# Hybrid decoder layer on eight cores: the first phase's ScalarE, VectorE and GpSimd work in another order and on other engines, and a constant bound subtracted in the softmax

### What does this kernel compute?

```python
h = rmsnorm(x, norm1_g) * (1.0 + sc1) + sh1
q, k, v, xr, gr = jnp.split(h @ w_in, [...], axis=-1)
q = rmsnorm(q.reshape(B, S, 8, 64), q_norm_g)        # per head
k = rmsnorm(k.reshape(B, S, 8, 64), k_norm_g)
attn = moba_attention(q, k, v)    # top 3 past blocks of 256 by q . mean(k of the block), plus the own block;
                                  # p = softmax(q . k / 8 over the chosen keys); p @ v
xr = causal_dwconv(xr, lru_conv_w, lru_conv_b)       # four taps
r, i = sigmoid(xr @ w_a + b_a), sigmoid(xr @ w_x + b_x)      # block diagonal
log_a = -8 * r * softplus(-lam); a = exp(log_a)
u = sqrt(-expm1(2 * log_a)) * (i * xr)               # then h_t = a_t h_(t-1) + u_t
lru = scan(a, u) * gelu(gr)
mix = concat([rmsnorm(lru), rmsnorm(attn)])
x = x + g1 * (mix @ w_out)
# then the channel sub-layer: norm, up-projection, three-tap conv, SiLU gate, down-projection
```

### Which lines change?

- ScalarE: the squares of the rows (`stats`) are taken two iterations ahead, among the tanh work at the end of an iteration; `rstd` stands at the start of the next; the root's Ln and Exp are put apart, behind the first and the third K square.
- The scaled rows (`norm`) are written by GpSimd and no longer by ScalarE, at the start of an iteration.
- The convolution's last tap with its bias is computed by VectorE from XR; ScalarE only copies the X bank to XR.
- GpSimd takes the block means (`means`) ahead of the casts to bfloat16 and no longer behind them.
- In the preparation, SMX = -8 max |gq gk| is computed; phase 2 adds it as the Exp's bias.

```diff
-            emptied = {... "X": (xt_ok, 4), ...}
+            emptied = {... "X": (xr_ok, 4), ...}
...
+                    d.need(d.put(e.tensor_tensor(out=GQR[:], in0=GQR[:], in1=GKR[:], op=ALU.mult)))
+                    d.need(d.put(e.tensor_reduce(out=SMX[:], in_=GQR[:], axis=AX.X, op=ALU.max, apply_absolute_value=True)))
+                    d.put(e.tensor_scalar(out=SMX[:], in0=SMX[:], scalar1=-8.0, scalar2=None, op0=ALU.mult))
...
 # ScalarE
-                        e.activation(out=XC[:, c, :], in_=bank("X", p, c)[:], func=AF.Identity, scale=CW[:, c, 3:4], bias=CB[:, c:c + 1]).then_inc(xt_ok, 1)
...
                     for p in range(NP):
-                        if p >= 1:
-                            root(p - 1)
-                        stats(p + 1, 0)
+                        rstd(p + 1)
                         ksquare(p, 0)
-                        stats(p + 1, 1)
+                        n = root_ln(p - 1)
                         ksquare(p, 1)
                         kln(p, 0)
-                        stats(p + 1, 2)
                         kexp(p, 0)
                         ksquare(p, 2)
+                        root_exp(n)
                         kln(p, 1)
-                        stats(p + 1, 3)
                         kexp(p, 1)
                         ksquare(p, 3)
                         kln(p, 2)
-                        rstd(p + 1)
...
-                        norm(p + 1, 0)    # likewise 1, 2, 3, among the Q and X work
...
                         aexp(p, 3)
+                        stats(p + 2, 0)
+                        stats(p + 2, 1)
                         gsquare(p, 0)
                         itanh(p, 0)
                         itanh(p, 1)
+                        stats(p + 2, 2)
                         gtanh(p, 0)
                         gsquare(p, 1)
                         itanh(p, 2)
                         itanh(p, 3)
+                        stats(p + 2, 3)
                         gtanh(p, 1)
...
 # VectorE, conv2
-                        for j in (2, 1, 0):
+                        for j in (3, 2, 1, 0):
+                                if j == 3:
+                                    last[c] = d.put(e.tensor_scalar(out=XC[:, c, :], in0=XR[:, c, 3:515], scalar1=CW[:, c, 3:4], scalar2=CB[:, c:c + 1], op0=ALU.mult, op1=ALU.add))
+                                    continue
...
 # GpSimd
+                    def norm(p, t):
+                        e.tensor_scalar(out=HN[:, t, :], in0=X[p % 2][:, t, :], scalar1=ST[p % 2][:, 8 + t:9 + t], scalar2=None, op0=ALU.mult).then_inc(hn_ok, 1)
...
                     for p in range(NP):
                         keep_halo(p)
+                        norm(p + 1, 0)    # likewise 1, 2, 3
+                        means(p)
                         to_bf16(p, 0)
                         to_bf16(p, 1)
                         scaled(p - 1, 256)
                         to_bf16(p, 2)
                         to_bf16(p, 3)
-                        means(p)
                         for c in range(4):
                             asquare(p, c)
...
 # phase 2, ScalarE
-                        e.activation(out=PP[n % 5][:, 0:w], in_=SB[n % 4][:, 0:w], func=AF.Exp, scale=0.125).then_inc(p_ok, 1)
+                        e.activation(out=PP[n % 5][:, 0:w], in_=SB[n % 4][:, 0:w], func=AF.Exp, scale=0.125, bias=SMX[:, 0:1]).then_inc(p_ok, 1)
```

More of the change, by code:

```diff
@@ L61, in build @@
     gk = din("gk", [128, 1])
+    gqr = din("gqr", [128, 64])
+    gkr = din("gkr", [128, 64])
     cw = din("cw", [128, 4, 4])
@@ L105, in build @@
         IDB = sbT("IDB", [128, 128], BF16); TRI = sbT("TRI", [128, 128], BF16); MKH = sbT("MKH", [128, 63], BF16)
-        FLG = sbT("FLG", [128, 1])
+        FLG = sbT("FLG", [128, 1]); SMX = sbT("SMX", [128, 1])
         CT = sbT("CT", [128, 8]); N2G = sbT("N2G", [128, 8]); MIXG = sbT("MIXG", [128, 8])
@@ L134, in build @@
             WAF = sb("WAF", [128, 4, 128]); WXF = sb("WXF", [128, 4, 128])
+            GQR = sb("GQR", [128, 64]); GKR = sb("GKR", [128, 64])
             PS0 = [ps("PS0_%d" % i, [128, 512]) for i in range(2)]
@@ L138, in build @@
                       (CW, cw), (CB, cb), (GQ, gq), (GK, gk), (FLG, flag), (PBT, pastb),
-                      (TRI, tri), (MKH, mkh), (N2G, n2g), (MIXG, mixg))
+                      (TRI, tri), (MKH, mkh), (N2G, n2g), (MIXG, mixg), (GQR, gqr), (GKR, gkr))
             const_in = sem("const_in")
@@ L303, in build @@
                      ("G", 0), ("I", 0), ("I", 1), ("G", 1), ("I", 2), ("I", 3)]
-            emptied = {"K": (kt_ok, 4), "Q": (qt_ok, 2), "X": (xt_ok, 4), "V": (v_ev, 4), "R": (r_ev, 4), "I": (i_ev, 4), "G": (g_ev, 2)}
+            emptied = {"K": (kt_ok, 4), "Q": (qt_ok, 2), "X": (xr_ok, 4), "V": (v_ev, 4), "R": (r_ev, 4), "I": (i_ev, 4), "G": (g_ev, 2)}
             def slot(kind, p, c):
@@ L534, in rstd @@
                         e.activation(out=ST[p % 2][:, 8:12], in_=ST[p % 2][:, 4:8], func=AF.Exp, scale=-0.5).then_inc(st_ok, 1)
-                    def norm(p, t):
-                        if t == 0:
-                            e.wait_ge(st_ok, p + 1)
-                            if p >= 1:
-                                e.wait_ge(tr_ok, 4 * p)
-                        e.activation(out=HN[:, t, :], in_=X[p % 2][:, t, :], func=AF.Copy, scale=ST[p % 2][:, 8 + t:9 + t]).then_inc(hn_ok, 1)
                     def ksquare(p, c):
@@ L580, in xevac @@
                             e.wait_ge(xl_ok, p)
-                            e.wait_ge(ix_ok, p)
                         e.activation(out=XR[:, c, 3:515], in_=bank("X", p, c)[:], func=AF.Copy).then_inc(xr_ok, 1)
-                        e.activation(out=XC[:, c, :], in_=bank("X", p, c)[:], func=AF.Identity, scale=CW[:, c, 3:4], bias=CB[:, c:c + 1]).then_inc(xt_ok, 1)
                     def vevac(p, t):
@@ L607, in itanh, with root_ln, root_exp @@
                         e.activation(out=I[:, c, :], in_=bank("I", p, c)[:], func=AF.Tanh, scale=0.5, bias=HBX[:, c:c + 1]).then_inc(i_ev, 1)
-                    def root(p):
+                    def root_ln(p):
                         e.wait_ge(a2_ok, 4 * p + 4)
-                        a.need(a.put(e.activation(out=R[:], in_=R[:], func=AF.Ln, scale=-0.25, bias=0.25)))
+                        return a.put(e.activation(out=R[:], in_=R[:], func=AF.Ln, scale=-0.25, bias=0.25))
+                    def root_exp(n):
+                        a.need(n)
                         e.activation(out=R[:], in_=R[:], func=AF.Exp, scale=0.5).then_inc(om_ok, 1)
@@ L641, in _ @@
                     for t in range(4):
-                        norm(0, t)
+                        stats(1, t)
                     for p in range(NP):
-                        nxt = p + 1 < NP
+                        if p + 1 < NP:
+                            rstd(p + 1)
+                        ksquare(p, 0)
                         if p >= 1:
-                            root(p - 1)
-                        if nxt:
-                            stats(p + 1, 0)
-                        ksquare(p, 0)
-                        if nxt:
-                            stats(p + 1, 1)
+                            n = root_ln(p - 1)
                         ksquare(p, 1)
                         kln(p, 0)
-                        if nxt:
-                            stats(p + 1, 2)
                         kexp(p, 0)
                         ksquare(p, 2)
+                        if p >= 1:
+                            root_exp(n)
                         kln(p, 1)
-                        if nxt:
-                            stats(p + 1, 3)
                         kexp(p, 1)
@@ L668, in _ @@
                         kln(p, 3)
-                        if nxt:
-                            norm(p + 1, 0)
                         kexp(p, 3)
@@ L673, in _ @@
                         qln(p, 0)
-                        if nxt:
-                            norm(p + 1, 1)
                         qexp(p, 0)
@@ L678, in _ @@
                         qln(p, 1)
+                        qexp(p, 1)
+                        xevac(p, 1)
                         if p >= 1:
                             ysquare(p - 1, 256)
[L681 to L684, removed]
                         xevac(p, 2)
-                        if nxt:
-                            norm(p + 1, 3)
                         if p >= 1:
@@ L702, in _ @@
                         aexp(p, 3)
+                        if p + 2 < NP:
+                            stats(p + 2, 0)
+                            stats(p + 2, 1)
                         gsquare(p, 0)
@@ L709, in _ @@
                         itanh(p, 3)
+                        if p + 2 < NP:
+                            stats(p + 2, 3)
                         gtanh(p, 1)
-                    root(NP - 1)
+                    root_exp(root_ln(NP - 1))
                     e.wait_ge(q_mm, 2 * NP + 1)
@@ L763, in conv2 @@
                         last = {}
-                        for j in (2, 1, 0):
```

(26 more changed lines are left out.)

### Where does the old version spend its time?

One profiled execution on the slowest core, in us unless ns is written; L12 is line 12 of the kernel. 1 busy time (PEld: TensorE's weight loads), 2 busy tenths in 40 slices (PEclk: granted clock), 3 DMA queues, 4 the chain that ended last, 5 costly groups with the idle time before them and its releaser, 6 DMA issues. The chain is left out here.

```text
span 3435.2 us, 81502 instructions; the slowest of 8 cores (3421.8 to 3435.2 us)
## 1 busy us (share of the span) xinstructions
PE 2919.2 (85%) x26151; PEld 1793.3 (52%) x26151; DVE 1624.1 (47%) x3842; ACT 2380.5 (69%) x4503; POOL 623.9 (18%) x830
## 2 busy tenths in 40 slices
PE   3576767676755999999999999979999999999998
PEld 1233333343333565665655556546666666666665
DVE  1366666666661222313112102246666666666665
ACT  0586877777754989989899999935554555545554
POOL 0113132323231010100111100012222222222222
PEclk8698888888886999999999999989999999999999
DMA  8312121212106141332425203111111111111100
GB/s 249 109 56 79 56 79 56 79 59 76 34 28 120 48 100 40 95 70 94 108 71 137 44 9 109 50 63 35 35 36 52 50 35 35 35 53 50 35 14 26
DMA packets 154612, 223.98 MB, mean 65 GB/s; under 512 B 11232, under 2 KB 118368, under 8 KB 152864
## 3 DMA queue, kind: packets, MB, share of 16 engines
q1 hardware_dynamic: 149856, 210.32, 21.0%
q0 software_dynamic: 4352, 8.46, 1.0%
HBM read 166.18 MB, written 52.58 MB: 64 GB/s over the span
## 5 line engine op out<-in xcount | busy, mean ns | idle before, releaser
L1190 ACT ACTIVATE PP<-SB 128x512 bf16<-128x512 f32 (+1 forms) x2208 | 1088.5, 762 | 62.7 <-PE SB L1133 42.3
L1531 ACT ACTIVATE ACC<-PU,FCB,FCW 128x256 f32<-128x256 f32 x704 | 394.8, 563 | 566.4 <-PE PU L1440 564.6
L1440 PE MATMUL PU<-HT,WUP 128*128 128x258 bf16 x5632 | 731.1, 274 | 45.9 <-DVE ACC L1614 37.5
L1440 PEld LDWEIGHTS PU<-HT,WUP 128*128 128x128 bf16 x5632 | 533.9, 98 | 259.0 <-issue 113.4
L1163 PEld LDWEIGHTS OB<-HEAD,PP 128*128 128x128 bf16 x8576 | 452.9, 99 | 348.3 <-issue 307.4
L1163 PE MATMUL OB<-HEAD,PP 128*128 128x65 bf16 x8576 | 629.8, 195 | 0.5 <-ACT PP L1190 0.2
L1133 PE MATMUL SB<-HEAD 96*128 96x256 bf16 x2048 | 567.5, 277 | 0.0
L1132 PE MATMUL SB<-HEAD 96*128 96x256 bf16 x2048 | 566.5, 277 | 0.4
L1609 DVE SCALAR_TENSOR_TENSOR ACC<-PU,FCW,ACC 128x256 f32<-128x256 f32 x704 | 336.4, 482 | 399.2 <-ACT ACC L1531 399.1
L1685 POOL TENSOR_TENSOR ACTT<-ACC 128x256 bf16<-128x256 f32 x352 | 256.4, 729 | 901.4 <-ACT ACC L1535 901.4
L1215 DVE RECIPROCAL RD<-OB 128x2 f32<-128x2 f32 x128 | 21.8, 170 | 794.4 <-PE OB L1163 690.5
(11 more groups left out here) (199 smaller groups left out, 3396.8 us busy)
## 6 DMA issues: line engine op xcount, KB each, us to landing
X<-xs SPq DMA_DIRECT2D x16, 2048.0 KB, 9.4
STG<-w_up SPq DMA_DIRECT2D x22, 1024.0 KB, 5.3
STG<-w_ada SPq DMA_DIRECT2D x16, 1024.0 KB, 7.6
XD<-xs SPq DMA_DIRECT2D x16, 1024.0 KB, 5.1
out<-XD SPq DMA_DIRECT2D x16, 1024.0 KB, 5.0
STG<-w_down SPq DMA_DIRECT2D x11, 1024.0 KB, 5.1
WIS<-w_in SPq DMA_DIRECT2D x8, 1280.0 KB, 14.6
WAS<-w_ada SPq DMA_DIRECT2D x4, 2048.0 KB, 14.7
```

Source lines behind the costliest of these rows:

```text
L1190: e.activation(out=PP[n % 5][:, 0:w], in_=SB[n % 4][:, 0:w], func=AF.Exp, scale=0.125).then_inc(p_ok, 1)
L1440: ins = e.matmul(PU[n % 3][:, 0:258], lhsT=WUP[:, kc, lo:lo + 128], rhs=HT3[q % 2][:, kc, :], start=kc == 0, stop=kc == 7)
L1531: e.activation(out=ACC[k % 3][:, half, :], in_=PU[n % 3][:, 0:256], func=AF.Identity, scale=FCW[:, mm, 0:1], bias=FCB[:, mm:mm + 1]).then_ ...
```

### How fast was the old version?

| what | value |
| --- | --- |
| time, median of three runs | 3438.76 us (3437.65 to 3494.32) |
| the profiled execution, its time and its span | 3436.75 us, 3435.2 us |
| stretch 300 to 1000 us (phase 1): busy PE, DVE, ACT, POOL | 499.3, 445.3, 525.8, 195.2 us of 700 |
| granted TensorE clock there | 0.88 |
| stretch 1130 to 2300 us (phase 2): busy PE, ACT | 1103.5, 1061.2 us of 1170 |
| stretch 2300 to 3435 us (phase 3): busy PE | 1081.4 us of 1135 |
| one iteration of phase 1 (the LRN product at 598.43 us, and again at 655.36 us) | 56.9 us |

### What was predicted before the run?

Waits between engines were taken to set phase 1's length. About 3 us and 1.8 us gained made about 4.8 us an iteration, times 15 is 72 us, so 3367 us, range 3318 to 3412.

### Faster or slower?

The kernel now needs 3.9% more time.

The changed kernel takes 3571.6 us (median of four, 3570.4 to 3573.8), against 3438.2 us before: a ratio of 1.0393 with a 95% interval of 1.0372 to 1.0413, so 3.9% slower, where 2.1% faster was forecast.

What follows compares the result with a forecast made beforehand.

Steps and rivals of the forecast that it cites:

- the bias of the softmax's Exp, read from a tile: Phase 2: the bias replaces a constant operand of an instruction that runs anyway, so phases 2 and 3 keep their times.
- The wait for the block means: Phase 1: TensorE's scores wait 5.5 us an iteration for the means; that wait goes, about 3 us gained.
- The start of an iteration: Phase 1, up to the convolution's end: 0.4 to 4 us an iteration gained, of which 1.8 us was taken.
- The convolution's last tap on VectorE: Phase 1: VectorE takes four more taps an iteration, of about 0.42 us each.
- The root: Phase 1: its Exp comes some 3 us later, before VectorE norms the first keys; from there VectorE's own chain binds.
- The block means, moved beside VectorE's work: Phase 1: means on GpSimd beside the scans and convolution bring more slowing of VectorE; no separate size given.
- The row scaling on GpSimd: Phase 1: ScalarE's scaled rows, 4 x 1.15 us, leave the chain; GpSimd gets some 7 us more work an iteration.
- The way to the other side that the prediction named: Phase 1: GpSimd stretches VectorE nearly all the time, 2 us an iteration lost, about 3470 us; slower had chance 0.06.

### Why was the prediction wrong?

**The main cause: the bias of the softmax's Exp, read from a tile.** The prediction said that the bias "replaces a constant operand of an instruction that runs anyway", so that the attention phase keeps its time. That step failed. With its bias read from a [128, 1] tile each Exp of that phase took about 85 ns more of ScalarE's time, and there are 2208 of them on an engine that had 63 us of idle time before them in 1151 us. Their busy time rose from 1088.5 to 1275.6 us and the phase from 1150.6 to 1329.6 us, +179 us. With the bias taken out and all else kept, the kernel took 3401.8 us; with the bias as an immediate (a number in the instruction itself) 3400.5 us; with zeros in the tile 3573.4 us; and with the bias alone put into the kernel before, the phase took 1317.1 us. So it is the operand, not its values and not the new order of the first phase.

The trace of the kernel before had the price, in its first phase. These are ScalarE's groups by line there, 300 to 1000 us (busy us, mean ns), all 128x512 from PSUM:

```profile
L562 ACT ACTIVATE SQR<-PN 128x512 f32<-128x512 f32 x50 | 29.7, 595 | 0.5 <-PE PN L401 0.4
...
L582 ACT ACTIVATE XR<-RING 128x512 f32<-128x512 f32 x52 | 30.6, 589 | 0.2 <-PE RING L376 0.2
...
L583 ACT ACTIVATE XC<-RING,CB,CW 128x512 f32<-128x512 f32 x52 | 40.6, 780 | 0.0
...
L607 ACT ACTIVATE I<-RING,HBX 128x512 f32<-128x512 f32 x48 | 31.5, 685 | 5.0 <-PE RING L414 5.0
```

The names behind the arrow are the tiles read. The Ln of L562 has a bias that isn't zero, but an immediate: 595 ns. With one [128, 1] tile (HBX) it is 685 ns, with two (CB and CW) 780 ns: some 95 ns for each. (The four functions differ; that the operand makes the difference, the runs with the Exp show.) 2208 x 95 ns is 210 us; ScalarE's busy time rose by 187 us, of which 179 us reached the end. Why an Exp in a row of Exps pays 85 ns and not 95 no run shows. The Trainium skill says the same in "ScalarE: Activation LUTs", section "What ACT_TABLE_LOAD costs": each [128, 1] pointer operand adds about 93 ns. The traces agree (685 - 589 = 96 ns, and 581 - 490 = 91 ns for the shortest Exp).

**The wait for the block means, and the end of an iteration of the first phase: right.** The prediction gave about 3 us an iteration for TensorE's scores no longer waiting for GpSimd's block means, with the row squares put into ScalarE's idle time. That wait, 71.2 us between 300 and 1150 us, is gone. From the end of the convolution to ScalarE's next table load, with which an iteration begins, the kernel before took 19.4 us and the changed one 16.4 us, in the mean over 13 iterations: 3.0 us gained. No run put the means back alone, so that they are what gained it is argued from the wait and not shown.

**The start of an iteration: the mechanism right, its size wrong.** Forecast were 1.8 us gained from that table load up to the end of the convolution; it took 36.9 us before and 37.4 us after, so 0.5 us were lost. An iteration gained 2.5 us (56.37 to 53.84 us) and not 4.8, and 15 x 2.5 us are 38 us: phase 1 gained 39 us and not 72. What the 1.8 us had too small or left out:

- The convolution's last tap on VectorE was priced at 0.42 us, by a product of the same size, and took 0.784 us in the mean, four times an iteration. With the taps back on ScalarE (and no bias) phase 1 ended 31.5 us earlier.
- The root, ScalarE's Ln and Exp by which VectorE multiplies before it norms the keys, comes some 3 us later, as was foreseen: VectorE's wait for it went from 2.4 to 5.6 us an iteration. With the Exp directly behind its Ln (and no bias), 28 us came back.
- The block means, moved beside VectorE's work, lengthened VectorE's 128x4 copy of the scan's state from 0.16 to 1.39 us in each of 15 iterations; the prediction foresaw that they hold up VectorE and gave it no price.

The row scaling on GpSimd was taken at some 7 us an iteration; it took some 12.4 us in 7 iterations, in which the root's product beside it took some 0.8 us more, and some 14 us in 7 others, in which the product kept its time. What the scaled rows alone cost phase 1 was not tried. The shortest tap took 0.526 us, the other three of an iteration 0.82 to 0.95 us; whether GpSimd's work beside them lengthened these no run shows.

**The way to the other side that the prediction named** was GpSimd stretching VectorE "by the same ratio nearly all the time" until phase 1 loses time. It took the ratio from six convolution steps of 4.05 us alone and 5.60 us beside GpSimd's LRN product. Step by step these 5.60 us are no ratio: the one step that started while the product ran took 2.29 us, until 0.56 us after the product's end, and the other five took 0.74 us each, as alone.

```profile
655.36 2.35 POOL L950 TENSOR_TENSOR LRN<-T,RS 128x1024 bf16<-128x1024 f32 x1
655.98 2.29 DVE L773 SCALAR_TENSOR_TENSOR XC<-XR,CW,XC 128x512 f32<-128x512 f32 x1
...
659.51 0.74 DVE L773 SCALAR_TENSOR_TENSOR XC<-XR,CW,XC 128x512 f32<-128x512 f32 x1
```

VectorE's added waits are there in the changed kernel, but phase 1 still gains; with the bias out the kernel is at 0.9862 of its old time. The forecast ended on the wrong side through a phase whose change it had set to zero.

### What carries over to other kernels?

Price an operand as one prices an instruction: on an engine that is already full, multiply what it adds by the count, and look in the same trace for the same form with and without it before calling it free. A constant known when the program is built belongs in the immediate; this one is computed from the weights on the chip, so the choice was between a fixed number, the tile at 179 us, and no bias. Where a diff touches two phases, cut the span at the phases first: here a gain of 39 us hid behind a loss of 179 us. Work moved to an engine with room can still hold up the engine beside it, one instruction waiting for another, and each move should be undone alone to see which of them pays.

### What did the runs show of the hardware?

- An activation of 128x512 took some 85 to 96 ns more for each [128, 1] operand, whatever stood in it (busy time of the 2208 Exps: 1275.3 us with zeros in the tile, 1275.6 us with -8 max |gq gk|, 1090.4 us with an immediate).
- GpSimd's product of a 128x1024 fp32 tile with a [128, 1] operand, written as bfloat16, took at least 2832 ns and 3305 ns in the mean, where its cast of half that size took 784 ns.
- VectorE and GpSimd held each other up here, one instruction behind the other's. Beside GpSimd's first sum of the block means (2.90 us, 2.12 us before), VectorE's copy of a 128x4 tile took 1.39 us and ended some 0.03 us after the sum, in all 15 iterations in which it started behind it; in the 16th, with no sum beside it, it took 0.17 us.
- Of the root's product on VectorE and a scaled row on GpSimd, the one that started first, by 0.1 to 0.25 us, kept its time (2.29 or 2.83 us) and the other was lengthened (to 4.76 us for the row, to 3.04 to 3.13 us for the product), 7 iterations each way. The Trainium skill names such contention between the two engines in "GPSIMD Engine Reference", section "8. Key points", for VectorE instructions in a two-port mode or with two inputs from SBUF; the traces agree for the root's product, which has two such inputs (2294 ns in the mean before, 2648 ns after).
